# Last layer's down projection: K tiles 6 to 21 by a seven-product block form, the residual turned through HBM

## The diff under test

K tiles 0 to 5 keep the direct form, now in two slots of three tiles for each column group. K tiles 6 to 21 are taken in two passes of eight K tiles. Each pass views activations (two requests of 256 tokens by two K halves) and weights (two K halves by two column halves of 512) as 2x2 blocks and forms their product with seven block products, each of 2 token tiles by 4 K tiles by three matmuls of 512 columns. Sums of activation blocks and of weight blocks are made on DVE; ACT and POOL split the weight operands, ACT and DVE the activation operands. Partial results are passed between PSUM regions by copies (`seeds`) and added into the output by `gather`. The residual is copied within HBM by sixteen transfers of 32-float runs, loaded in one transfer and turned by four transposes of 128 partitions. The norm of tokens 256 to 511 comes before the last product.

```diff
@@ constants
-OCH = [(0, 4), (4, 4), (8, 4), (12, 4), (16, 3), (19, 3)]
+OCH = [(0, 3), (3, 3)]
...
+PK = sum(n for _, n in OCH)
+KH = 4
+PASSES = (FT - PK) // (2 * KH)
+STEPS = 7 * PASSES
+assert PK + 2 * KH * PASSES == FT
...
+    x_turned = nc.dram_tensor("x_turned", [P, 4, KT, TOK, 32], F32, kind="Internal")
...
-    gain_fin = sb("gain_fin", 199, [P, D_MODEL])
-    y_tok = sb("y_tok", 48, [P, TOK, D_MODEL])
-    x_tk = sb("x_tk", 64, [P, TOK, D_MODEL])
-    y_sq = sb("y_sq", 131, [P, 2 * CW])
-    y_ssq = sb("y_ssq", 133, [P, TOK, 2])
-    y_rms = sb("y_rms", 134, [P, TOK])
+    gain_fin = sb("gain_fin", 203, [P, D_MODEL])
+    y_tok = sb("y_tok", 119, [P, TOK, D_MODEL])
+    x_quads = sb("x_quads", 135, [P, 4, KT, TOK, 32])
+    y_sq = sb("y_sq", 80, [P, 2 * CW])
+    y_ssq = sb("y_ssq", 115, [P, TOK, 2])
+    y_rms = sb("y_rms", 115.25, [P, TOK])
+    quarter = [sb(f"quarter{i}", kb, [P, KH, 2 * CW]) for i, kb in enumerate((48, 56, 64, 72, 0, 8))]
+    d_hi = [sb(f"d_hi{i}", 16 + 8 * i, [P, KH, 2 * CW], F32R) for i in range(2)]
+    d_lo = [sb(f"d_lo{i}", 32 + 8 * i, [P, KH, 2 * CW], F32R) for i in range(2)]
+    t_hi = [sb(f"t_hi{i}", kb, [P, KH, SEQ], F32R) for i, kb in enumerate((99, 107, 195))]
+    t_lo = [sb(f"t_lo{i}", kb, [P, KH, SEQ], F32R) for i, kb in enumerate((103, 111, 199))]
+    t_sum = [sb(f"t_sum{i}", 135 + 4 * i, [P, KH, SEQ]) for i in range(3)]
+    m5_t = sb("m5_t", 147, [P, 2, 2 * CW])
...
+    C11, C12, C21, M5 = (banks[:, i:i + 2, :] for i in (0, 2, 4, 6))
+    def held(p):
+        spare, b, c, e, d = 5, 1, 2, 3, 4
+        a = 0
+        for _ in range(p):
+            a, b, c, e, spare = spare, e, a, b, c
+        return [quarter[i] for i in (a, b, c, d, e)]
+    def weights_of(Q):
+        a, b, c, d, e = held(Q // 7)
+        return (a, e, a, d, b, d, c)[Q % 7]
+    def operand_of(Q):
+        k, q = PK + 2 * KH * (Q // 7), Q % 7
+        if q in (1, 2, 4, 6):
+            return t_sum[{1: 0, 2: 1, 4: 2, 6: 1}[q]][:, :, :]
+        return block_of_g(k + KH * (q > 0), int(q == 5))
+    def block_of_g(k, n):
+        return g_f32[:, k:k + KH, SEQ * n:SEQ * (n + 1)]
@@ SyncE
+                if (l, i) == (DEPTH - 1, 4):
+                    sp.wait_ge(spilled2, 16 * DEPTH)
+                    whole = x_spill2.ap().rearrange("p m (t c q) -> p m t c q", t=TOK, c=4)
+                    for a in range(4):
+                        for c in range(4):
+                            sp.dma_start(x_turned.ap()[32 * c:32 * c + 32, a], whole[32 * a:32 * a + 32, :, :, c, :])\
+                              .then_inc(x_turned_out, 16)
...
+                wd = w_down[l].rearrange("(t p) c -> p t c", p=P)
+                for n in range(4):
+                    g, (k0, m) = n // 2, OCH[n % 2]
+                    s = S_D + n
+                    if n == 3:
+                        sp.wait_ge(block_done, 7 * DEPTH * SZ)
+                        sp.wait_ge(gated_ok, DEPTH * FSLOT * 2)
+                        sp.wait_ge(x_turned_out, 16 * 16)
+                        sp.dma_start(x_quads[:, :, :, :, :], x_turned.ap()).then_inc(x_quads_in, 16)
+                    if n < 2:
+                        sp.wait_ge(s_add, 4 * (l * SZ + s - 2 - S_S) + 4)
+                        sp.wait_ge(s_lo, 4 * (l * SZ + s - 2 - S_S) + 4)
+                    else:
+                        sp.wait_ge(lo_vector, low_n(l, s - 2))
+                        sp.wait_ge(lo_pool, low_n(l, s - 2))
+                    sp.dma_start(raw[s % 2][:, 0:2 * m, :].rearrange("p (k two) c -> p k (two c)", two=2),
+                                 wd[:, k0:k0 + m, g * 2 * CW:(g + 1) * 2 * CW]).then_inc(raw_in[s % 2], 16)
+                for p in range(PASSES):
+                    for i, (role, kh, out) in enumerate(((0, 0, 0), (1, 0, 1), (2, 1, 1), (3, 1, 0))):
+                        if p == 0 and i == 3:
+                            sp.wait_ge(lo_vector, low_n(l, S_D + 2))
+                            sp.wait_ge(lo_pool, low_n(l, S_D + 2))
+                        if p == 1 and i == 0:
+                            sp.wait_ge(lo_vector, low_n(l, S_D + 3))
+                            sp.wait_ge(lo_pool, low_n(l, S_D + 3))
+                        if p and i == 1:
+                            sp.wait_ge(d_lo_ok, 2 * (7 * (p - 1) + 2))
+                            sp.wait_ge(d_sum_ok, 4 * (p - 1) + 3)
+                        if p and i == 2:
+                            sp.wait_ge(d_lo_ok, 2 * (7 * (p - 1) + 3))
+                            sp.wait_ge(d_sum_ok, 4 * (p - 1) + 4)
+                        if p and i == 3:
+                            sp.wait_ge(d_lo_ok, 2 * (7 * (p - 1) + 6))
+                        k = PK + 2 * KH * p + KH * kh
+                        sp.dma_start(held(p)[role][:, :, :], wd[:, k:k + KH, out * 2 * CW:(out + 1) * 2 * CW])\
+                          .then_inc(quarter_in[p][i], 16)
@@ GpSimd
-                for n in range(2, 12):
-                    split(S_D + n, n=2 * OCH[n % 6][1])
+                for n in range(2, 4):
+                    split(S_D + n, n=2 * OCH[n % 2][1])
+                for Q in range(STEPS):
+                    src, w = weights_of(Q), Q % 2
+                    for part in range(2):
+                        ks = slice(2 * part, 2 * part + 2)
+                        pool.wait_ge(d_hi_ok, 2 * Q + part + 1)
+                        nc.gpsimd.tensor_tensor(d_lo[w][:, ks, :], src[:, ks, :], f32(d_hi[w][:, ks, :]), ALU.subtract)\
+                          .then_inc(d_lo_ok, 1)
@@ ScalarE
+        def quarter_hi(Q):
+            p, q, w = Q // 7, Q % 7, Q % 2
+            src = weights_of(Q)
+            if Q < 2:
+                sc.wait_ge(proj_done, proj_n(DEPTH - 1, S_D + 2 + Q, 1))
+            else:
+                sc.wait_ge(d_done, 2 * (Q - 1))
+            if q in (0, 3, 6):
+                i = {0: 0, 3: 3, 6: 2}[q]
+                sc.wait_ge(quarter_in[p][i], 16)
+            else:
+                sc.wait_ge(d_sum_ok, 4 * p + {1: 1, 2: 3, 4: 2, 5: 4}[q])
+            for part in range(2):
+                ks = slice(2 * part, 2 * part + 2)
+                nc.scalar.activation(d_hi[w][:, ks, :], src[:, ks, :], ACT.Copy).then_inc(d_hi_ok, 1)
+        def operand_high(Q):
+            p, q = Q // 7, Q % 7
+            if Q == 0:
+                sc.wait_ge(block_done, 7 * DEPTH * SZ)
+                sc.wait_ge(gated_ok, DEPTH * FSLOT * 2)
+            if Q >= 3:
+                sc.wait_ge(d_done, 2 * (Q - 2))
+            if q in (1, 2, 4, 6):
+                sc.wait_ge(t_sum_ok, 4 * p + {1: 1, 2: 2, 4: 3, 6: 4}[q])
+            nc.scalar.activation(t_hi[Q % 3][:, :, :], operand_of(Q), ACT.Copy).then_inc(t_hi_ok, 1)
+        def seeds(Q):
+            p, q = Q // 7, Q % 7
+            out, src = {0: (C12, C11), 1: (m5_t, M5), 2: (C21, C12)}[q]
+            for t in range(2):
+                if t == 0 and p == 0 and q != 1:
+                    sc.wait_ge(y_add_ok, 8)
+                if t == 0 and p:
+                    sc.wait_ge(d_add, 6 * (p - 1) + {0: 5, 1: 4, 2: 6}[q])
+                sc.wait_ge(d_done, 2 * Q + t + 1)
+                nc.scalar.activation(out[:, t, :], src[:, t, :], ACT.Copy).then_inc(d_seed, 1)
...
+        split_slot(DEPTH - 1, S_D + 2, n=2 * OCH[0][1])
+        nc.scalar.preload_act_table_set(LN_EXP)
+        operand_high(0)
+        split_slot(DEPTH - 1, S_D + 3, n=2 * OCH[1][1])
+        quarter_hi(0)
+        operand_high(1)
+        for Q in range(STEPS):
+            if Q + 1 < STEPS:
+                quarter_hi(Q + 1)
+            if Q + 2 < STEPS:
+                operand_high(Q + 2)
+            if Q % 7 < 3:
+                seeds(Q)
+            if Q == STEPS - 3:
+                out_squares(0, 0, 0, 2)
+                out_squares(0, 1, 1, 2)
+            if Q == STEPS - 2:
+                out_squares(1, 2, 2, 4)
+                out_squares(1, 3, 3, 4)
+        out_squares(0, 2, 4, 5)
+        out_squares(0, 3, 5, 5)
+        out_rms(0, slice(2, 4))
+        out_squares(1, 0, 6, 6)
+        out_rms(1, slice(0, 1))
+        out_squares(1, 1, 7, 7)
+        out_first(0)
+        out_rms(2, slice(1, 2))
+        out_first(1)
@@ VectorE
-                def turn_residual(a):
-
-                    if a == 0:
-                        ve.wait_ge(block_done, 7 * DEPTH * SZ)
-                        ve.wait_ge(reloaded2, 16 * DEPTH)
-                    for c in range(4):
-                        src = x_res[32 * a:32 * a + 32, :, :].rearrange("f m (t c q) -> f m t c q", t=TOK, c=4)[:, :, :, c, :]
-                        dst = x_tk[32 * c:32 * c + 32, :, :].rearrange("q t (m a f) -> q m t a f", m=KT, a=4)[:, :, :, a, :]
-                        last = nc.vector.transpose(dst, src)
-                    last.then_inc(x_tk_ok, 1)
...
+        def turn_residual():
+            ve.wait_ge(x_quads_in, 16)
+            for a in range(4):
+                dst = y_tok[:, :, :].rearrange("q t (m a f) -> q m t a f", m=KT, a=4)[:, :, :, a, :]
```

(225 more changed lines are left out.)

## The computation

```python
D_MODEL, DEPTH, D_FF = 1024, 2, 2816          # two requests of 256 tokens each
def conv_gated_mlp(h, w_up, conv_w, conv_b, w_down):
    up = h @ w_up
    pad = jnp.pad(up, ((0, 0), (1, 1), (0, 0)))
    conv = sum(pad[:, j:j + s] * conv_w[j] for j in range(3)) + conv_b
    a, b = jnp.split(conv, 2, axis=-1)
    return (jax.nn.gelu(a) * b) @ w_down       # K = 2816, 22 tiles of 128
# in trunk, for each of the 2 layers, after the mixing half:
    x = x + conv_gated_mlp(rmsnorm(x, g_ffn[l]), w_up[l], conv_w[l], conv_b[l], w_down[l])
return rmsnorm(x, g_final)                     # the output, token by token
```

## Baseline

| | before |
|---|---|
| time, median of 3 runs | 1683.23 us (1683.02 to 1683.39) |
| span of the profiled execution | 1681.6 us |
| PE busy | 1673.0 us (99%) |
| DVE busy | 1004.9 us (60%) |
| ACT busy | 832.6 us (50%) |
| POOL busy | 805.6 us (48%) |
| chain that ended last | PE 98% |
| transfers | 182.77 MB, mean 109 GB/s |

### Its profile

How to read it: one execution, slowest core, us unless ns; L and a number is a source line. 1 busy time by engine, 2 the same in 40 slices (tenths; PEclk the granted TensorE clock), 3 DMA queues, 4 the chain that set the end, 5 groups by cost and what they waited for, 6 DMA issues and landing times.

```text
span 1681.6 us, 24045 instructions
## 1 busy us (share of the span) xinstructions
PE 1673.0 (99%) x8873; PEld 1445.6 (86%) x8873; DVE 1004.9 (60%) x1640; ACT 832.6 (50%) x1509; POOL 805.6 (48%) x808
## 2 busy tenths in 40 slices
PE   9999999999999999999999999999999999999998
PEld 7888888888888899988888888888888888999886
DVE  4778876533338967661246788755333489666642
ACT  4676754222245566662255667432223555667322
POOL 3444332433354788854344334334333547888432
PEclk9999999999999999999999999999999999999999
DMA  7422223233333333342352222322342423333422
GB/s 253 136 76 76 76 97 105 75 100 112 129 135 100 101 101 101 102 162 94 97 197 82 94 76 76 101 97 78 100 150 85 142 98 101 101 101 101 163 95 82
DMA packets 147319, 182.77 MB, mean 109 GB/s; under 512 B 3040, under 2 KB 130706, under 8 KB 146194
## 3 DMA queue, kind: packets, MB, share of 16 engines
q1 hardware_dynamic: 147090, 181.35, 32.6%
q10 hardware_dynamic: 128, 0.09, 0.0%
HBM read 170.92 MB, written 10.50 MB: 108 GB/s over the span
## 4 chain that ended last, share of the span: by engine, by line
PE 98%; ACT 0%; DVE 0%; POOL 0%; issue 0%; ACTq 0%; POOLq 0%
PE banks L1852 19%; PE banks L1853 19%; PE banks L1854 19%; PE banks L2088 6%; PE banks L2093 5%; PE banks L2089 5%; PE banks L1887 3%; PE banks L1888 3%; PE banks L1889 3%; PE banks L2167 2%; PE banks L2169 2%; PE banks L2168 2%; PE banks L1916 2%; PE banks L1943 2%; PE banks L2018 1%; PE banks L1927 1%
## 5 line engine op out<-in xcount | busy, mean ns | idle before, releaser
L630 POOL TENSOR_TENSOR w_lo<-raw,w_hi 128x256 fp32r<-128x256 f32 x636 | 514.2, 843 | 784.9 <-ACT w_hi L732 784.9
L1852 PE MATMUL banks<-xg_hi,w_hi 128*128 128x512 f32 x896 | 350.2, 391 | 0.0
L1853 PE MATMUL banks<-xg_lo,w_hi 128*128 128x512 f32 x896 | 349.1, 390 | 0.0
L1854 PE MATMUL banks<-xg_hi,w_lo 128*128 128x512 f32 x896 | 348.7, 389 | 0.0
L1279 DVE TENSOR_TENSOR w_lo<-raw,w_hi 128x768 fp32r<-128x768 f32 (+2 forms) x118 | 100.9, 855 | 175.0 <-ACT w_hi L731 174.8
L1854 PEld LDWEIGHTS banks<-xg_hi,w_lo 128*128 128x128 f32 x896 | 168.2, 188 | 35.5
L1852 PEld LDWEIGHTS banks<-xg_hi,w_hi 128*128 128x128 f32 x896 | 168.4, 188 | 33.8 <-issue 0.2
L1853 PEld LDWEIGHTS banks<-xg_lo,w_hi 128*128 128x128 f32 x896 | 168.4, 188 | 33.5 <-issue 0.2
L731 ACT ACTIVATE w_hi<-raw 128x768 fp32r<-128x768 f32 (+2 forms) x119 | 87.4, 735 | 173.4 <-PE banks L1854 87.9
L732 ACT ACTIVATE w_hi<-raw 128x1280 fp32r<-128x1280 f32 (+3 forms) x119 | 158.8, 1335 | 0.0
L673 POOL TENSOR_TENSOR a_lo<-raw,a_hi 128x1024 fp32r<-128x1024 f32 (+1 forms) x56 | 104.9, 1874 | 40.2 <-ACT a_hi L1042 40.2
(11 more groups left out here) (239 smaller groups left out, 3845.2 us busy)
## 6 DMA issues: line engine op xcount, KB each, us to landing
raw<-in_w_in SPq DMA_DIRECT2D x55, 1024.0 KB, 5.1
raw<-in_w_up SPq DMA_DIRECT2D x44, 1024.0 KB, 5.1
raw<-in_w_br SPq DMA_DIRECT2D x16, 1024.0 KB, 5.0
raw<-in_w_down SPq DMA_DIRECT2D x12, 1024.0 KB, 5.1
x_spill<-x_res SPq DMA_DIRECT2D x4, 2048.0 KB, 7.4
x_res<-x_spill SPq DMA_DIRECT2D x4, 2048.0 KB, 9.5
raw<-in_w_out SPq DMA_DIRECT2D x8, 1024.0 KB, 5.1
raw<-in_w_down SPq DMA_DIRECT2D x8, 896.0 KB, 4.7
```

The source lines that it names most:

```text
L630: last = nc.gpsimd.tensor_tensor(w_lo[p_][:, k, :], raw[p_][:, k, :], f32(w_hi[p_][:, k, :]), ALU.subtract)
L1852: nc.tensor.matmul(out, w_hi[w][:, k, cols], x_hi[:, a, :], start=first and k == 0, stop=False)
L1853: nc.tensor.matmul(out, w_hi[w][:, k, cols], x_lo[:, a, :], start=False, stop=False)
L1854: mm = nc.tensor.matmul(out, w_lo[w][:, k, cols], x_hi[:, a, :], start=False, stop=last and k == kt - 1)
```

## Expected

TensorE's back-to-back down-projection matmuls were taken as the bound: 10.9 us saved less 5 us of stalls, about 6 us gained, less a little for a late transfer, giving 1678.5 us, 8 times in 10 between 1674 and 1691.

## On the chip

Run time went up by 2.2%.

| | before | after |
|---|---|---|
| time, median | 1683.31 us | 1719.6 us (1718.04 to 1720.06) |
| ratio | | 1.0215, 95% interval 1.0201 to 1.023 |
| span of the profiled execution | 1681.6 us | 1716.2 us |
| mean granted TensorE clock | 0.999 | 0.991 |

The kernel became slower by 36 us, where 5 us less had been forecast. These are lines of the page after: engines, the last parts of its slices, and the chain of waits.

The account below looks back on a forecast made before the run.

Parts of the forecast that it names:

- Fewer matmuls, 10.9 us: TensorE, down projection: 480 matmuls in place of 528 at 0.227 us each, 10.9 us saved, all on the path.
- Both fit: Block form: POOL's 4.8 us fits a product's 5.46 us, and DVE's 33 us fits a pass's 38.2 us.
- The loss in stalls, 5 us forecast: Block form and shortened direct slots: TensorE waits on chains of helper work, 5 us lost in all.
- the up to 1 us forecast: Direct form, where the slots grow short: up to 1 us lost.
- the places forecast: About 1 us at the second product, 1 at the third, 1 to 1.5 at the fifth of each pass.
- gives nothing back: Tail behind the last matmul: keeps its members and about 6.5 us, so no gain there.
- The rival, that the residual's copy in HBM holds up the up weights: Up weights' queue: copy holds it 31 us against some 20 us of lead; about 1690 us; slower given 0.28.

## Afterwards

### Why the prediction was wrong

**The main cause.** DVE and POOL shut each other out while both read their operands from SBUF (for DVE: both inputs), and the change put 1,024-element pieces of both into the 5.46 us of each product. In the changed kernel a DVE subtraction of 128x1024 with two SBUF inputs took 3.4 us beside a busy POOL and 1.21 us beside an idle one. DVE's addition into the output took 3.33 us with two SBUF inputs beside a busy POOL, and 1.21 us with one input in PSUM, whether POOL was busy or not. When the low parts of the weights were moved from POOL to DVE, which gives DVE 28 instructions more and takes nothing away, the time fell from 1719.6 to 1685.5 us; part of that is DVE's shorter time for a piece, 1.2 us for POOL's 2.41. When POOL's pieces were halved, DVE's wait for them halved from 2.1 to 1.1 us, and the time was 1708.3 us. The Trainium skill, page "SBUF — State Buffer", section "Who interferes with whom", states that a DVE instruction with two SBUF inputs contends with a GpSimd instruction that reads SBUF. It also says there that the port pair which the two share is an exclusive lock. The traces agree, with 3.4 against 1.21 us, and with a wait that followed the length of POOL's piece.

**Fewer matmuls, 10.9 us: right.** The count falls from 528 to 480 at 0.227 us. With POOL's low weights left out and the same 480 matmuls the kernel took 1676.2 us, 6.7 us less than before. That is near the 10.9 less 1.8 us of waits and a tail that was 2.0 us longer.

**"Both fit": the step that failed.** The prediction set POOL's 4.8 us a product and DVE's 33 us a pass each against TensorE's time alone, as two budgets. They are one budget wherever both read SBUF: POOL's pieces, and every DVE instruction with both inputs there. For a pass that is 14 x 2.41 = 33.7 us of POOL and, of DVE, 7 operands, 4 sums and 2 gathers from `m_t` at 1.14 us apiece when back to back, and 4 weight sums at 2.2: 13 x 1.14 + 4 x 2.2 = 23.6 us. Together they make 57 us against 38.2 of TensorE, and a pass took some 60. The 2.41 us had come from the up projection's section, where nearly all DVE instructions beside these pieces have an input in `banks`. A few have not, and there the trace of the kernel before already showed the lock. An addition of 128x512 took 2.82 us beside a POOL piece of 1,024 and 0.69 us where POOL was idle (timelines of DVE and POOL, start us, us):

```profile
1404.94 2.82 DVE L1600 TENSOR_TENSOR s<-raw,s 128x512 f32<-128x512 f32 x1
1434.26 0.69 DVE L1600 TENSOR_TENSOR s<-raw,s 128x512 f32<-128x512 f32 x1
```
```profile
1404.83 2.39 POOL L673 TENSOR_TENSOR a_lo<-raw,a_hi 128x1024 fp32r<-128x1024 f32 x1 [2.35 <-ACT a_hi L1042]
```

**The loss in stalls, 5 us forecast.** By the profiled executions the terms are: 10.9 us saved; TensorE waited 32.2 us for DVE's low operands and 1.0 for POOL's low weights in the block form; it waited 1.4 us for DVE where the direct slots had grown short, of the up to 1 us forecast; the slower clock took about 10 us (block form 119.9 us, less 336 x 0.227 = 76.3 of matmuls and 33.2 of waits); the tail behind the last matmul took 7.8 us (1708.4 to 1716.2) in place of 6.5. The sum is +35, the spans differ by 34.6. Of the places forecast, the second and fifth product of each pass were right, but at 1 to 1.5 us each where they lost 5.0 to 6.0 and 7.8 us. The third lost only 0.5 us. The seventh, which was not forecast, lost 2.8 us in each pass.

**The clock was not in the sum at all.** After gaps of 5 to 8 us the matmuls started 0.43 us apart for some 3 us. The granted clock there was 0.50, TensorE's lower level of 1.2 GHz, and 0.89 over the block form. It fell once more, 1.5 us after a gap of 2.8 us had ended, and not after the other gap of that length. With POOL's work left out, and the gaps with it, the clock of the stretch was 1.00, and the matmuls were busy 76.9 us in place of 86.7, which agrees with the 10 us. No run changed the clock alone, so what it cost the kernel is not shown. The chain of waits runs through slow matmuls only at the two fifth products, where they took about 2 us a pass longer; elsewhere a faster TensorE would mostly have waited longer for DVE (an estimate from the chain).

**The tail "gives nothing back": off by 1 to 2 us.** In the changed kernel it took 7.8 us, and with POOL's work left out 8.5 us (1665.9 to 1674.4), not 6.5. DVE has the norms of token tiles 2 and 3 ahead of the last additions into tiles 0 and 1. The sum for tile 0 was complete 12 matmuls, 2.7 us, before the last matmul ended, but DVE came to it only at 1708.3 us, at that end.

**The rival, that the residual's copy in HBM holds up the up weights: did not happen.** Its price assumed 0.030 us of an engine for a run of 128 bytes. The sixteen transfers were issued from 1400.1 to 1415 us and landed some 3.6 us behind, so about 18 us for 16,384 runs on 16 engines, 0.018 us each (an estimate); TensorE was busy for all of the 50 us about it. With the residual's part alone the kernel took 1683.33 us, the time before.

### What to carry to other kernels

Add the SBUF-to-SBUF time of DVE and that of POOL into one budget, and compare the sum with TensorE's time; an input named `banks` takes a DVE instruction out of it. If the sum does not fit, moving POOL's share to DVE can be faster, since POOL takes 2.41 us for what DVE does in 1.14 to 1.21; here it gave back 34 of the 36 us, and DVE was then full. Before a measured mean is carried to a new stage, look at what the other engine ran beside it, and how long its pieces were. Look also for one line and one width with two durations in the trace: here 0.69 and 2.82 us stood in the trace of the kernel before.

### What was not expected of the hardware

The lock costs both sides. POOL's pieces of 1,024 went from 2.41 to 3.25 us, and DVE's instructions took 100.5 us over the block form in place of 56.1 without POOL's work. DVE's wait was at most about the piece under way: 2.1 us beside pieces of 1,024, 1.1 us beside pieces of 512, and a weight sum of 2,048 took 4.47 us in place of 2.28. A full-width transpose of 128x1024 took 1.22 us, as long as one of 32x1024 took before (1.235 us), so turning the residual fell from 19.8 to 4.7 us of DVE; it was off the path and changed nothing.
